# v by channels for two heads and by block products for six, with the gate slabs ahead of them

## What was changed

v is split. The first two heads (512 columns) run plainly with 512-column matmuls, by channels: x and their weights land in nine pieces of channels, and each piece is multiplied into all eight PSUM banks as it comes, for one side of 1024 tokens and then for the other. The other six heads become twelve quads (`quad_v`) of seven products with 256-column matmuls, three pairs of heads in four quads each; the weights of a pair lie in one buffer. Thirteen of the sixteen gate slabs (26 quads) move from behind mixer B to the front: eight quads ahead of the first v quad, then two after each of the first six and one after each of the last six. A quad takes three PSUM banks instead of four, the fourth result staying in SBUF, and the two banks left over serve the mixes and the halo rows. The order of the work on VectorE, ScalarE, GpSimd and the queues follows.

```diff
+G_HEAD = [(0, 0), (1, 0), (0, 1), (1, 1), (2, 0), (2, 1), (3, 0), (3, 1)]
+G_REST = [(s, tp) for s in range(4, 13) for tp in range(2)]
+V_QUADS = [(pair, tp, cp) for pair in range(1, 4) for tp in range(2) for cp in range(2)]
+ORDER = [("g", s, tp) for s, tp in G_HEAD]
+for _i in range(12):
+    ORDER.append(("v", _i, 0))
+    for _s, _tp in (G_REST[2 * _i:2 * _i + 2] if _i < 6 else G_REST[_i + 6:_i + 7]):
+        ORDER.append(("g", _s, _tp))
...
+def raw_slot(w): return w % 2 if w < 13 else (w - 12) % 3
+RAW_TURN = [[raw_slot(x) for x in range(w)].count(raw_slot(w)) for w in range(NSLAB)]
+RAW_PREV = [max([x for x in range(w) if raw_slot(x) == raw_slot(w)], default=-1) for w in range(NSLAB)]
...
+UNITS = [(0, tp, cp) for tp in range(2) for cp in range(2)] + V_QUADS
+
+
+MIX_AT = {4 + i: q_v(i) + 2 for i in range(12)}
+MIX_AT.update({0: 1, 1: 1, 2: 5, 3: 6})
+MX_SLOT = [m % 5 for m in range(16)] + [m % 2 for m in range(16, 64)]
+MX_TURN = [MX_SLOT[:m].count(MX_SLOT[m]) for m in range(64)]
...
-    def b11(q): return ps[:, 4 * (q % 2), :]
-    def b21(q): return ps[:, 4 * (q % 2) + 1, :]
-    def b12(q): return ps[:, 4 * (q % 2) + 2, :]
-    def b22(q): return ps[:, 4 * (q % 2) + 3, :]
-    def bank(q, k): return (b11, b22, b12, b21)[k](q)
+    def b11(q): return ps[:, 3 * (q % 2), :]
+    def b21(q): return ps[:, 3 * (q % 2) + 1, :]
+    def b12(q): return ps[:, 3 * (q % 2) + 2, :]
+    def done_tile(q, k): return (b11(q), TB[q % 2], b12(q), b21(q))[k]
...
-        def v_group(g):
-            pair, tp, t = V_GROUPS[g]
-            for i, (hh, c) in enumerate(V_ITEMS[g]):
-                n = 8 * g + i
-                h = v_head(g, hh)
-                wv = RAW[raw_slot(h)].rearrange("p (k c) -> p k c", k=KC)
-                if c == 0:
-                    raw(h)
-                if pair == 0 and hh == 0 and c % 2 == 0:
-                    e.wait_ge(s_x[4 * tp + 2 * t + c // 2], 32)
-                if n >= 4:
-                    e.wait_ge(s_gv, n - 3)
-                for k in range(KC):
-                    xk = xplain(tp, k % 2, t).rearrange("p (h k t) -> p h k t", h=2, k=8)
-                    m = e.matmul(ps[:, n % 4, 0:256], xk[:, c // 2, k // 2, (c % 2) * 128:(c % 2 + 1) * 128], wv[:, k, :],
-                                 start=(k == 0), stop=(k == KC - 1))
-                m.then_inc(s_v, 1)
...
+        def product_v(out, cp, x, w, more=False):
+            for cc in range(2):
+                o = (2 * cp + cc) * 128
+                for k in range(8):
+                    m = e.matmul(out[:, cc * 256:(cc + 1) * 256], x[:, k, o:o + 128], vk(w)[:, k],
+                                 start=(cc == 0 and k == 0 and not more), stop=(k == 7), skip_group_check=True)
+            m.then_inc(s_q, 1)
+
+        def first_v(tp, b, grp):
+            for par in ((0,), (1,), (0, 1))[min(grp, 2)]:
+                slot = slots_of(grp).start
+                k = 2 * slot + par
+                m = e.matmul(ps[:, b, :], XRP[tp][:, 2 * (b // 4) + par, slot, (b % 4) * 128:(b % 4 + 1) * 128], W0[:, k, :],
+                             start=(k == 0), stop=(k == KC - 1))
+            return m
+
+
+        def first_pass(tp, last):
+            for grp in range(9 - last):
+                e.wait_ge(s_x[tp][grp], 16)
+                if tp == 0:
+                    e.wait_ge(s_w0[grp], 16)
+                for b in ((2, 3, 4, 5, 6, 7, 0, 1) if tp == 1 else range(8)):
+                    if tp == 1 and grp == 0:
+                        e.wait_ge(s_g0, b + 1)
+                        if b < 2:
+                            e.wait_ge(s_rsc, b + 1)
+                    first_v(tp, b, grp)
+            for b in range(8):
+                for grp in range(9 - last, 9):
+                    if b == 0:
+                        e.wait_ge(s_x[tp][grp], 16)
+                        if tp == 0:
+                            e.wait_ge(s_w0[grp], 16)
+                    m = first_v(tp, b, grp)
+                m.then_inc(s_p0, 1)
...
+        def quad_v(q):
+            i, s = ORDER[q][1], SIDE_OF[q]
+            pair, tp, cp = V_QUADS[i]
+            n = 4 * (pair - 1)
+            e.wait_ge(s_vr, 16 * pair)
+            mixes(q, 0)
+            e.wait_ge(s_con, 4 * (q - 2) + 1)
+            product_v(b11(q), cp, XR[s][0], vplain(0, 0))
+            mixes(q, 1)
+            e.wait_ge(s_con, 4 * (q - 2) + 4)
+            e.wait_ge(s_vw, n + 2)
+            product_v(b21(q), cp, XR[s][4], VSUM[:, 0])
+            mixes(q, 2)
+            e.wait_ge(s_vw, n + 3)
+            product_v(b12(q), cp, XR[s][2], vplain(1, 0))
+            mixes(q, 3)
+            e.wait_ge(s_s2, q + 1)
+            product_v(b11(q), cp, XR[s][1], vplain(0, 1), more=True)
+            mixes(q, 4)
+            e.wait_ge(s_st, 5 * q + 1)
+            product_v(b21(q), cp, XR[s][5], VSUM[:, 1], more=True)
+            mixes(q, 5)
+            e.wait_ge(s_st, 5 * q + 2)
+            e.wait_ge(s_vw, n + 4)
+            product_v(b12(q), cp, XR[s][3], VSUM[:, 2], more=True)
+            mixes(q, 6)
+            e.wait_ge(s_st, 5 * q + 3)
+            product_v(b21(q), cp, XR[s][6], vplain(1, 1), more=True)
...
+        first_pass(0, 1)
         e.wait_ge(s_tri, 1)
         e.wait_ge(s_ones, 1)
         for half in range(2):
-            e.matmul(ps[:, 4 + half, :], S_ONE, S_WSF2[:, half * 512:(half + 1) * 512], start=True, stop=True).then_inc(s_setp, 1)
-        for g in range(1, 16):
-            v_group(g)
-            mix(g - 1)
-        quad(0)
-        mix(15)
-        for q in range(1, NQ):
-            quad(q)
+            e.wait_ge(s_g0, half + 1)
+            e.matmul(ps[:, half, :], S_ONE, S_WSF2[:, half * 512:(half + 1) * 512], start=True, stop=True).then_inc(s_setp, 1)
+        first_pass(1, 2)
+        for q in range(NQ):
+            if q < U0 and ORDER[q][0] == "v":
+                quad_v(q)
+            else:
+                quad(q)
...
-            e.tensor_tensor(out=b22(q), in0=TB, in1=b21(q), op=ALU.add).then_inc(s_st, 1)
+            e.tensor_tensor(out=TB[q % 2], in0=TB[q % 2], in1=b21(q), op=ALU.add).then_inc(s_st, 1)
...
+        def vsum(pair, i):
+            n = 4 * (pair - 1)
+            last = 7 * (q_v(4 * pair - 5) + 1) if pair > 1 else 0
+            x, y, op, out = ((vplain(1, 0), vplain(0, 0), ALU.subtract, VSUM[:, 1]), (VSUM[:, 1], vplain(1, 1), ALU.add, VSUM[:, 0]),
+                             (vplain(1, 0), vplain(1, 1), ALU.add, vplain(1, 0)), (vplain(0, 1), VSUM[:, 0], ALU.subtract, VSUM[:, 2]))[i]
+            if i == 0:
+                e.wait_ge(s_vr, 16 * pair)
+                if last:
+                    e.wait_ge(s_q, last)
+                else:
+                    e.wait_ge(s_mp, 16)
+            if i in (1, 3):
+                e.wait_ge(s_vw, n + i)
+            e.tensor_tensor(out=out, in0=x, in1=y, op=op).then_inc(s_vw, 1)
...
+        for q in range(8, U0):
+            before = ORDER[q - 1][1] if ORDER[q - 1][0] == "v" else -1
+            after = V_QUADS[ORDER[q + 1][1]][0] if q + 1 < U0 and ORDER[q + 1][0] == "v" and ORDER[q + 1][1] in (4, 8) else 0
+            here = ORDER[q][1] if ORDER[q][0] == "v" else -1
+            begin(q)
+            mix_outs(q, 0)
+            if before >= 0:
+                v_stats(before, 2)
+                v_normal(before, 0)
+            ta(q)
+            if before >= 0:
+                v_stats(before, 3)
+            tb(q)
+            if before >= 0:
+                v_normal(before, 1)
+            mix_outs(q, 1)
+            if here >= 0:
+                v_stats(here, 0)
+            if after:
+                vsum(after, 0)
+                vsum(after, 1)
+            c22(q)
+            mix_outs(q, 2)
+            if after:
+                vsum(after, 2)
+            c12(q)
+            if here >= 0:
+                v_stats(here, 1)
+            if after:
+                vsum(after, 3)
+            c21(q)
+            mix_outs(q, 3)
...
+        def load_x(tp, grp):
+            slot = slots_of(grp)
+            blocks = (slice(0, 4, 2), slice(1, 4, 2), slice(0, 4))[min(grp, 2)]
+            e.dma_start(out=XRP[tp][:, blocks, slot.start, :], in_=xT_d[8 * tp + slot.start][:, blocks, :]).then_inc(s_x[tp][grp], 16)
+
+        def load_w0(grp):
+            slot = slots_of(grp).start
+            k0, k1 = ((0, 1), (1, 2), (0, 2))[min(grp, 2)]
+            e.dma_start(out=W0[:, 2 * slot + k0:2 * slot + k1, :],
+                        in_=w_v0_d[slot][:, k0 * 512:k1 * 512].rearrange("p (k c) -> p k c", c=512)).then_inc(s_w0[grp], 16)
+
+        def load_v(pair):
+            if pair == 1:
+                e.wait_ge(s_vh, NG)
+            else:
+                e.wait_ge(s_q, 7 * (q_v(4 * pair - 5) + 1))
+            e.dma_start(out=VRAW, in_=w_v_d[pair - 1]).then_inc(s_vr, 16)
...
+        for grp in range(9):
+            load_x(0, grp)
+            load_w0(grp)
+        for grp in range(9):
+            load_x(1, grp)
```

(348 more changed lines are left out.)

495 lines of the change are left out of this document (243 added, 252 removed).

## The program it belongs to

```
p = x @ W_in            # x (2, 8192, 2048), W_in (2048, 9*2048), f32
uA, vA, zA, xB, cB, bB, zB, gA, gB = split(p)
# mixer A, 8 heads of 256 columns, chunks of 128 positions
v  = layer_norm(gelu(vA))                    # over the 256 columns of a head
ya = gelu(uA) * (tril(W_s[h]) @ v + b_s[h]) * silu(zA)
# mixer B
yb = bB * causal_depthwise_conv3(cB * xB) * silu(zB)
merged = sigmoid(gA + ba) * (ya @ W_oa) + sigmoid(gB + bb) * (yb @ W_ob)
x = layer_norm(2**0.25 * x + merged @ W_out)
```

## Baseline

| | |
|---|---|
| runs of the kernel before, us | 2510.59, 2464.35, 2628.7 (median 2510.59) |
| the profiled execution, us | 2464.59 |
| its span on the slowest core, us (all cores) | 2463.0 (2454.1 to 2463.0) |
| TensorE busy, us | 2415.0 (98%) |
| VectorE busy, us | 1508.0 (61%) |
| ScalarE, GpSimd busy, us | 504.5, 341.9 |
| mean granted TensorE clock | 0.997 to 0.998 on all cores |

### Profiler output for the unedited kernel

How to read it: one execution, slowest core, us unless ns; L and a number is a source line. 1 busy time by engine, 2 the same in 40 slices (tenths; PEclk the granted TensorE clock), 3 DMA queues, 4 the chain that set the end, 5 groups by cost and what they waited for, 6 DMA issues and landing times.

```text
span 2463.0 us, 37301 instructions; the slowest of 8 cores (2454.1 to 2463.0 us)
## 1 busy us (share of the span) xinstructions
PE 2415.0 (98%) x12804; PEld 1205.7 (49%) x12804; DVE 1508.0 (61%) x2430; ACT 504.5 (20%) x777; POOL 341.9 (14%) x313
## 2 busy tenths in 40 slices
PE   5999999999999999999999999999999999999998
PEld 4999644444444444444444444444444443444443
DVE  2777755555565765766657663434447777774866
ACT  1222233333312222121121222222220000000211
POOL 2111122222100000000000000000002232221432
PEclk9999999999999999999999999999999999999999
DMA  9744545445447465656562335454476589659562
GB/s 160 149 107 103 149 118 134 112 107 126 110 69 124 87 109 101 102 95 110 88 112 48 65 78 149 113 149 113 144 251 227 171 290 302 211 191 322 188 232 93
DMA packets 87734, 351.65 MB, mean 143 GB/s; under 512 B 7296, under 2 KB 40192, under 8 KB 58624
## 3 DMA queue, kind: packets, MB, share of 16 engines
q0 software_dynamic: 19920, 151.01, 32.4%
q1 hardware_dynamic: 58640, 189.35, 22.6%
q10 hardware_dynamic: 8992, 8.92, 1.0%
HBM read 360.79 MB, written 122.68 MB: 196 GB/s over the span
## 4 chain that ended last, share of the span: by engine, by line
PE 94%; DMA 3%; DVE 2%; issue 1%; POOL 0%; DVEq 0%; ACT 0%; SPq 0%; ACTq 0%; POOLq 0%
PE ps L331 75%; PE ps L449 9%; PE ps L348 9%; DMA arena<-xT 1%; DMA arena<-g_s 1%; DVE arena L608 1%; PE ps L362 1%; DMA arena<-w_q 1%; PE ps L369 1%; DVE arena L626 0%; POOL arena L1055 0%; DVE ps L643 0%; DVE arena L717 0%; DVE arena L664 0%; DVE arena L652 0%
## 5 line engine op out<-in xcount | busy, mean ns | idle before, releaser
L331 PE MATMUL ps<-arena 128*128 128x512 bf16 x8960 | 1939.5, 379 | 10.9 <-DVE arena L626 7.2
L331 PEld LDWEIGHTS ps<-arena 128*128 128x128 bf16 x8960 | 874.0, 98 | 1068.0 <-issue 19.9
L608 DVE TENSOR_TENSOR arena<-arena 128x1024 bf16<-128x1024 bf16 x384 | 280.8, 745 | 20.0 <-DMA arena<-wo_s 4.4
L635 DVE TENSOR_TENSOR ps<-arena,ps 128x512 f32<-128x512 f32 x160 | 111.3, 696 | 258.0 <-PE ps L331 257.8
L348 PE MATMUL ps<-arena 128*128 128x256 bf16 x2048 | 230.8, 276 | 27.1 <-DMA arena<-xT 25.7
L348 PEld LDWEIGHTS ps<-arena 128*128 128x128 bf16 x2048 | 201.7, 99 | 53.1 <-issue 28.2
L449 PE MATMUL ps<-arena 128*128 128x512 bf16 x1024 | 221.2, 379 | 0.0
L459 ACT ACTIVATE arena<-ps 128x512 f32<-128x512 f32 x160 | 95.6, 597 | 562.9 <-PE ps L331 561.5
L980 POOL DMA_DIRECT2D arena<-w_q x64 | 34.8, 544 | 1148.7 <-PE ps L331 1110.2
L626 DVE TENSOR_TENSOR arena<-ps,arena 128x512 f32<-128x512 f32 x160 | 110.0, 688 | 129.9 <-PE ps L331 129.7
L630 DVE TENSOR_TENSOR arena<-ps,arena 128x512 f32<-128x512 f32 x160 | 110.1, 688 | 96.2 <-PE ps L331 96.2
(11 more groups left out here) (61 smaller groups left out, 919.3 us busy)
## 6 DMA issues: line engine op xcount, KB each, us to landing
arena<-w_q POOLq DMA_DIRECT2D x64, 1024.0 KB, 11.1
arena<-wo_s POOLq DMA_DIRECT2D x32, 1024.0 KB, 9.4
g_s<-arena SPq DMA_DIRECT2D x29, 1024.0 KB, 4.8
arena<-g_s SPq DMA_DIRECT2D x58, 512.0 KB, 9.7
y_s<-arena SPq DMA_DIRECT2D x32, 768.0 KB, 6.9
arena<-y_s SPq DMA_DIRECT2D x24, 1024.0 KB, 15.8
mx_s<-arena SPq DMA_DIRECT2D x64, 256.0 KB, 3.9
arena<-mx_s SPq DMA_DIRECT2D x16, 1024.0 KB, 7.2
```

The source lines that it names most:

```text
L331: m = e.matmul(out, lhs[:, k], rhs[:, k], start=(k == 0 and not more), stop=(k == 7), skip_group_check=more)
L608: e.tensor_tensor(out=sums[:, k], in0=x, in1=y, op=op).then_inc(s_ws, 1)
L635: e.tensor_tensor(out=b22(q), in0=TB, in1=b21(q), op=ALU.add).then_inc(s_st, 1)
```

## Expected

TensorE, busy 2415 of 2463 us, was taken to bound the kernel. From the profiled 2464.6 us, 24 less for work, 6 less for the start and 18 more for new waits gave 2452 us, range 2428 to 2485.

## On the chip

Change in run time: +2.5%.

The changed kernel takes 2526.47 us (median of four runs, 2525.41 to 2528.52). Against the kernel before it is 1.0251 times as long, with a 95% interval of 1.0226 to 1.0276: 2.5% slower, some 62 us. The profiled execution's slowest core spans 2524.6 us.

The account below looks back on a forecast made before the run.

Parts of the forecast that it names:

- the v products would cost about 24 us less: TensorE's v products: 230.8 us become 206.9 us with two heads in wide and six in narrow matmuls, 23.9 us less.
- the start would idle 6 us less: Start of the kernel: TensorE idles about 21 us instead of 27 by 77 us, 6 us less.
- the way to a slower kernel that I had named, half the rate: Start: 2 KB pieces of x halve the load rate, some 40 us more idle, about 2500 us; over 2% slower had 0.09.
- the 11.5 that were priced: Loads before the first quad goes on: x 8.4 MB, two heads of v 2.1 MB, first slab 1.05 MB; about 72 us.
- the new waits would be 18 us: New waits after the change: some 10 us for the last pair's weights, perhaps 8 us in small waits elsewhere.
- The wait for the last pair's weights: Before the last pair of heads: weights load in 15 to 20 us against one 12.1 us gate quad, some 10 us stall.
- small waits elsewhere: New waits other than the stall for the last pair's v weights: perhaps 8 us.
- VectorE's share of 75% and its mixed order: In the v stage VectorE is already 75% busy, and its order now mixes statistics, evictions and sums; no separate size given.
- The handovers from quad to quad: Handovers now cost 4 us in the u stage and should stay so.

## Looking back

### Why the prediction was wrong

Main cause: the front stage, where TensorE had been busy almost without a gap, became one in which it waits. Between 92 and 700 us it idles 61.2 us where it idled 4.0, and the v work saved is spent again on matmuls at the lower clock. The largest single part is GpSimd: its three subtractions of 8 us held VectorE's first weight sums, and with them on VectorE the kernel took 2509.6 us instead of 2526.5. With that, a second gate quad ahead of the quads that need the last pair's weights, and ScalarE's copy ahead of a gelu, it took 2497.4. So three named waits are 29 of the 62 us, measured.

The forecast was 12 us less, the result is 62 us more. Of these 74 us, 44 are waits (39 from 92 to 700 us, 5 behind it), 25 are work that did not fall, and 5 are the start.

- That the v products would cost about 24 us less was right in size at the full rate, where 22 us were saved. In the trace it was 13.7: 230.8 us became 153.0 plus 64.1, and the 64.1 are 8.7 us over the full rate, most of it at the lower clock while x landed. Most of that cost nothing, as TensorE waited for x and the weights anyway; behind the last piece of x, 30 matmuls took 8.04 us instead of 6.5.
- That the start would idle 6 us less failed. The rate was as forecast (161 GB/s over 92 us), and pieces of x of 2 KB instead of 8 KB slowed it little (154 GB/s over the first 62 us, before 160), so the way to a slower kernel that I had named, half the rate, did not come about. But 14.8 MB moved by then, at that rate, not the 11.5 that were priced: the second slab and the constants of the mix (a store of 1 MB among them) move beside the first. The last piece of x was there at 83.9 us, and 8.0 us of products stand behind it. So the first gate quad began at 91.8 us, not 77, and idle time up to there was 26.3 us against 27.1.
- That the new waits would be 18 us failed, and by itself turned the sign: they were 57 us. The wait for the last pair's weights was foreseen (10 us, measured 11.8). Against the 8 us for "small waits elsewhere", which came from no row, stood 15.3 us behind GpSimd, 8.8 us behind a gelu on ScalarE, 2.6 us behind a store of gate results that held ScalarE, 6.2 us behind the last mixes' stores, 7.0 us in twelve v quads whose fourth result waits for statistics, and 8.3 us of mixes. VectorE's share of 75% and its mixed order had been named, but not priced; what counted was the order in which it came to each piece, and who held it.
- The forecast had no term for TensorE's clock. Behind the six longest waits of this stretch its rows show the lower of its two levels, 1.2 instead of 2.4 GHz: in the 15.3 us wait the granted clock falls to 0.50, and the 48 matmuls that follow take 13.04 us, for which 10.4 are the full rate. The six places cost about 14 us (each row less its count times 0.2165 us). That is as much as the v products had saved in the trace, so that total busy time did not fall at all. The Trainium skill, "TensorE: Matmul & The Clock Gate", section "HAM oscillation — how this bites in real kernels", tells of a matmul kernel in which the wait for the next piece of an operand brings the lower clock back every time; the trace agrees behind these six waits, and not behind the shorter ones.
- The handovers from quad to quad in the rest of the kernel were forecast as unchanged. Behind 700 us idle time rose from 16.9 to 21.4 us, a small miss. Three PSUM banks per quad cost no more than that there: the stretch is busy 98.8% of the time, before 99.0%.

What is left open: with the three edits, the stores of the last mixes ahead of a load, and the statistics of v over 16 of the 256 columns, the kernel still takes 2486.9 us, 22 more than before, although its v products are 22 us less work at the full rate. On the slowest core of that trace, core 0, TensorE still idles 30.8 us from 92 to 700 us against 4.0, in some twenty waits; the longest, 6.3 us, is again ScalarE's copy behind a store of gate results, which no run changed. The other seven cores idle 17.1 to 24.9 us there and are done 6.7 us and more earlier. Behind 700 us core 0 idles 35.8 us and the others 18.7 to 27.5, but the records of 199 of its 8960 quad products are missing, which makes its idle time look longer than it is. Why that core waits longer than the others was not tried. The lower clock's share was read from the traces only; no run set it alone.

### What to carry to other kernels

A stage that keeps the bounding engine busy without a gap is worth more than its work: cutting 22 us of products out of it, by a scheme that needs sums, evictions and statistics from in-order engines, opened 57 us of waits. Before such a move, lay out each engine's order for one round of the new stage, and ask of each item that the bounding engine needs what stands in front of it and what may hold that. Ask too which elementwise work of GpSimd runs at the same time as VectorE's: a few long instructions there can stop VectorE for their whole length.

### What the runs showed of the hardware that was not expected

GpSimd's subtraction of two bf16 tiles of 128x4096 takes 7.9 to 8.2 us, and while it ran a 128x1024 sum of two SBUF tiles on VectorE took 8.2 to 8.5 us instead of 0.7; the same subtractions took VectorE 2.29 us each. Another kind of instruction of VectorE suffers as well: eight norms of 128x256 took 5.88 us beside GpSimd's additions and 2.67 us without:

```profile
59.09 5.88 DVE L834 TENSOR_SCALAR arena<-arena 128x256 bf16<-128x256 f32 x8 [1.63 <-POOL arena L1316]
...
73.26 2.67 DVE L834 TENSOR_SCALAR arena<-arena 128x256 bf16<-128x256 f32 x8
```

The Trainium skill, "GPSIMD Engine Reference", section "Specifications", has the two engines share their SBUF interfaces, with contention for VectorE's instructions in a 2-port performance mode or with two SBUF inputs. The runs agree for the sums, which read two SBUF tiles, and show its size here: VectorE was held for the whole of GpSimd's instruction. Whether the norms, which read one, ran in such a mode, no run here shows.
